# Attention heads of a two-block transformer kernel: where the third and fourth query block's probabilities are transposed, and one product for the meta keys

### What does this kernel compute?

```python
z = n @ w_in[l]                                    # q, k, v, glu, g_att, g_conv
s = jnp.einsum('bqhmd,bkhmd->bhmqk', qb, kf)       # two maps m of 64 dimensions per head
p = jax.nn.softmax(jnp.where(mask, s, NEG_INF), axis=-1)
a = p[:, :, 0] - lam * p[:, :, 1]
o = jnp.einsum('bhqk,bkhe->bqhe', a, vf)           # 128 value dimensions per head
y_att = (_rms(o, subln_w[l]) * (1.0 - lambda_init)) ...
m = jax.nn.sigmoid(g_att) * y_att + jax.nn.sigmoid(g_conv) * y_conv
```

### What was edited?

1. Order of the transposes. `probs(a, 2)` no longer stands between part 2 and part 3; as `probs(b, 2)` it is the first thing in the next step, ahead of `scores(a, 0)`. `probs(b, 3)` moves behind `scores(a, 1)`. On ACT both copies, `copy_probs(b, 2)` and `copy_probs(b, 3)`, stand ahead of `exps(a, 0)`.
2. Meta keys. POOL gathers the 16 meta probabilities of each query block in a tile `pm` of four groups of 32 columns (four copies of 128x16 per head) and repeats the meta values in `vr` (one copy of 128x4x16 per head). One 128x128 transpose of `pm`, in `probs(b, 3)`, replaces the four small ones; one of `vr` replaces that of the values. ACT copies the turned values into the diagonal blocks of `vm` with four copies of 16x128, and `outputs` makes one product of 128 rows and 512 columns out of the four of 16 rows. The meta queries' own probabilities (`pmeta`) are turned with `probs(a, 1)` in place of `probs(a, 0)`, into `aTp`.
3. Columns. Parts 0 and 3 of the heads compute columns 12 to 527 only (48 products of 258 columns instead of 264), and the gating covers four meta columns instead of 16.
4. DVE clears `vm`, `pm`, `vr` and the uncomputed query columns once, at the beginning.

```diff
@@ tiles
-        vtok = at("vtok", [128, TT + 1, 128])
+        vtok = at("vtok", [128, TT, 128])
+        pm = at("pm", [128, TT, 32])
+        vr = at("vr", [128, TT, 32])
-        aTm = at("aTm", [NM, S + NM])
+        aTm = at("aTm", [128, 128])
+        aTp = at("aTp", [NM, NM])
+        vm = at("vm", [128, TT, 128])
@@ POOL
+            for a in range(NH):
+                pool.wait_ge(s_ea, evacuated(2 * (N_HEAD + 2 * a) + (2 if a else 3))[1])
+                if a:
+                    pool.wait_ge(s_at, 5 * (a - 1) + 1)
+                pool.tensor_copy(vr[:, :, 0:NM], qkv[:, a % 2, 2:3, 0:NM].to_broadcast([128, TT, NM])).then_inc(s_vrp, 1)
+                if a:
+                    pool.wait_ge(s_at, 5 * (a - 1) + 5)
+                for t in range(TT):
+                    pool.wait_ge(s_cb, 4 * a + t + 1)
+                    pool.tensor_copy(pm[:, t, 0:NM], prob[:, PO[t]:PO[t] + NM]).then_inc(s_mp, 1)
@@ PE: values
-                tr(psP[1][0:NM, 1, 0:128], qkv[:, a % 2, 2, 0:NM], ident[:]).then_inc(s_at, 1)
+                pe.wait_ge(s_vrp, a + 1)
+                tr(psP[1][:, 1, 0:128], vr[:].rearrange("p t c -> p (t c)"), ident[:]).then_inc(s_at, 1)
@@ PE: probs
-                ins = tr(psP[1][0:NM, 1, 0:128], prob[:, PO[t]:PO[t] + NM], ident[:])
-                if t == 0:
+                if t == 3:
+                    pe.wait_ge(s_mp, TT * a + TT)
+                    ins = tr(psP[1][:, 1, 0:128], pm[:].rearrange("p t c -> p (t c)"), ident[:])
+                if t == 1:
                     ins = tr(psP[1][0:NM, 1, 128:128 + NM], pmeta[:, 0, :], ident[0:NM, 0:NM])
@@ PE: outputs
-                mm(psP[1][0:NM, 1, 0:128], aTm[:, S:S + NM], vtok[0:NM, TT, :], start=True, stop=True)
-                for t in range(TT):
-                    mm(o[t], aTm[:, 128 * t:128 * (t + 1)], vtok[0:NM, TT, :], start=(t == 0), stop=False)
+                mm(psP[1][0:NM, 1, 0:128], aTp[:], vm[0:NM, 0, :], start=True, stop=True)
+                mm(psP[1][:, 0, :], aTm[:], vm[:].rearrange("p t e -> p (t e)"), start=True, stop=False)
@@ PE: part
+                cols = (0, HT) if 0 < q < 3 else (C3, H3)
@@ PE: the steps
                 if b >= 0:
-                    probs(b, 3)
+                    probs(b, 2)
                 if 0 <= a < NH:
                     scores(a, 0)
                     scores(a, 1)
+                if b >= 0:
+                    probs(b, 3)
...
                 part(h, 2)
-                if 0 <= a < NH:
-                    probs(a, 2)
@@ ACT
             def exps(a, t):
                 act.wait_ge(s_ma, 4 * a + t + 1)
+                if a and t == 0:
+                    act.wait_ge(s_mp, TT * a)
...
             def copy_values(a):
                 act.wait_ge(s_at, 5 * a + 1)
-                fn(vtok[:, 0:TT, :], psP[1][:, 0, :].rearrange("p (j e) -> p j e", j=TT), ACT.Copy)
-                fn(vtok[0:NM, TT, :], psP[1][0:NM, 1, 0:128], ACT.Copy).then_inc(s_ac, 1)
+                fn(vtok[:], psP[1][:, 0, :].rearrange("p (j e) -> p j e", j=TT), ACT.Copy).then_inc(s_ac, 1)
+                for t in range(TT):
+                    fn(vm[32 * t:32 * t + NM, t, :], psP[1][32 * t:32 * t + NM, 1, 0:128], ACT.Copy)
...
-                ins = fn(aTm[:, 128 * t:128 * (t + 1)], psP[1][0:NM, 1, 0:128], ACT.Copy)
-                if t == 0:
-                    ins = fn(aTm[:, S:S + NM], psP[1][0:NM, 1, 128:128 + NM], ACT.Copy)
+                if t == 3:
+                    ins = fn(aTm[:], psP[1][:, 1, 0:128], ACT.Copy)
+                if t == 1:
+                    ins = fn(aTp[:], psP[1][0:NM, 1, 128:128 + NM], ACT.Copy)
...
                 if b >= 0:
+                    copy_probs(b, 2)
                     copy_probs(b, 3)
...
                 empty(h, 2)
-                if 0 <= a < NH:
-                    copy_probs(a, 2)
@@ DVE
+            V.memset(qkv[:, :, 0, 0:C3], 0.0)
+            for z in (vm, pm, vr):
+                V.memset(z[:], 0.0)
```

More of the change, by code:

```diff
@@ L331, in program @@
         s_cb = sem("probs_combined")
+        s_mp = sem("meta_probs_gathered")
+        s_vrp = sem("meta_values_repeated")
         s_at = sem("attention_transposed")
@@ L860, in probs @@
                     o = PO[t] + NM + 128 * j
-                    tr(psP[1][:, 0, 128 * j:128 * (j + 1)], prob[:, o:o + 128], ident[:])
-                ins = tr(psP[1][0:NM, 1, 0:128], prob[:, PO[t]:PO[t] + NM], ident[:])
-                if t == 0:
+                    ins = tr(psP[1][:, 0, 128 * j:128 * (j + 1)], prob[:, o:o + 128], ident[:])
+                if t == 3:
+                    pe.wait_ge(s_mp, TT * a + TT)
+                    ins = tr(psP[1][:, 1, 0:128], pm[:].rearrange("p t c -> p (t c)"), ident[:])
+                if t == 1:
                     ins = tr(psP[1][0:NM, 1, 128:128 + NM], pmeta[:, 0, :], ident[0:NM, 0:NM])
@@ L894, in part @@
                         pe.wait_ge(s_ed, evacuated(2 * N_HEAD - 2)[1])
-                    project((psP[0], psS[1], psP[0], psP[1])[q], n, half, X, 0, HT, 2 if q > 1 else None)
+                    project((psP[0], psS[1], psP[0], psP[1])[q], n, half, X, *cols, 2 if q > 1 else None)
                 elif h < NH:
-                    project(psP[0], n, half, X, 0, HT, 1)
+                    project(psP[0], n, half, X, *cols, 1)
                 elif h == NH and q < 3:
@@ L1470, in empty @@
                 elif q == 3:
-                    dst, width, func, scale = yT[:, h, :], HT, ACT.Tanh, 0.5
+                    dst, width, func, scale = yT[:, h, C3:T], H3, ACT.Tanh, 0.5
+                elif q == 0:
+                    dst, width, func, scale = qkv[:, h % 2, 0, C3:T], H3, ACT.Copy, 0.125
                 else:
@@ L1496, in copy_values @@
                 act.wait_ge(s_at, 5 * a + 1)
-                fn(vtok[:, 0:TT, :], psP[1][:, 0, :].rearrange("p (j e) -> p j e", j=TT), ACT.Copy)
-                fn(vtok[0:NM, TT, :], psP[1][0:NM, 1, 0:128], ACT.Copy).then_inc(s_ac, 1)
+                fn(vtok[:], psP[1][:, 0, :].rearrange("p (j e) -> p j e", j=TT), ACT.Copy).then_inc(s_ac, 1)
+                for t in range(TT):
+                    fn(vm[32 * t:32 * t + NM, t, :], psP[1][32 * t:32 * t + NM, 1, 0:128], ACT.Copy)
             def copy_probs(a, t):
                 act.wait_ge(s_at, 5 * a + t + 2)
-                fn(aT[:, 0:t + 1, 128 * t:128 * (t + 1)], psP[1][:, 0, 0:128 * (t + 1)].rearrange("p (j q) -> p j q", j=t + 1), ACT.Copy)
-                ins = fn(aTm[:, 128 * t:128 * (t + 1)], psP[1][0:NM, 1, 0:128], ACT.Copy)
-                if t == 0:
-                    ins = fn(aTm[:, S:S + NM], psP[1][0:NM, 1, 128:128 + NM], ACT.Copy)
+                ins = fn(aT[:, 0:t + 1, 128 * t:128 * (t + 1)], psP[1][:, 0, 0:128 * (t + 1)].rearrange("p (j q) -> p j q", j=t + 1), ACT.Copy)
+                if t == 3:
+                    ins = fn(aTm[:], psP[1][:, 1, 0:128], ACT.Copy)
+                if t == 1:
+                    ins = fn(aTp[:], psP[1][0:NM, 1, 128:128 + NM], ACT.Copy)
                 ins.then_inc(s_ac, 1)
@@ L2099, in gated @@
                 V.scalar_tensor_tensor(yT[:, c, NM:T], yT[:, c, NM:T], 1.0, ps[:, 0, :], ALU.add, ALU.mult)
-                V.scalar_tensor_tensor(yT[:, c, 0:NM], yT[:, c, 0:NM], 1.0, ps[:, 1, 0:NM], ALU.add, ALU.mult).then_inc(s_oy, 1)
+                V.scalar_tensor_tensor(yT[:, c, C3:NM], yT[:, c, C3:NM], 1.0, ps[:, 1, C3:NM], ALU.add, ALU.mult).then_inc(s_oy, 1)
             def centred(first, last):
```

### What does the profiler show before the change?

How to read it: one execution, slowest core, us unless ns; L and a number is a source line. 1 busy time by engine, 2 the same in 40 slices (tenths; PEclk the granted TensorE clock), 3 DMA queues, 4 the chain that set the end, 5 groups by cost and what they waited for, 6 DMA issues and landing times.

```text
span 1569.2 us, 25521 instructions
## 1 busy us (share of the span) xinstructions
PE 1539.3 (98%) x10044; PEld 1374.4 (88%) x10044; DVE 1125.6 (72%) x1586; ACT 661.8 (42%) x1035; POOL 11.4 (1%) x26
## 2 busy tenths in 40 slices
PE   7999999999999999999999999999999999999998
PEld 7998989999999999999988888878778788888887
DVE  5899888888665577777774448897748988787223
ACT  5223455555662443334333434753546333333112
POOL 0000000000000000000000011000000000000000
PEclk9999999999999999999999999999999999999999
DMA  6223212222223233232223243322122233332221
GB/s 176 81 80 93 69 55 54 55 81 55 74 62 108 81 84 105 80 106 81 80 66 111 77 117 86 81 55 68 55 81 81 81 107 97 90 107 94 108 81 54
DMA packets 235294, 131.63 MB, mean 84 GB/s; under 512 B 20920, under 2 KB 228676, under 8 KB 235220
## 3 DMA queue, kind: packets, MB, share of 16 engines
q1 hardware_dynamic: 234836, 130.40, 29.6%
q0 software_dynamic: 384, 0.20, 0.0%
HBM read 128.48 MB, written 2.10 MB: 83 GB/s over the span
## 4 chain that ended last, share of the span: by engine, by line
PE 78%; DVE 15%; ACT 5%; issue 1%; DMA 0%; DVEq 0%; ACTq 0%
PE psP L660 26%; PE psS L660 21%; PE psP L725 8%; DVE conv L2028 6%; PE psP L1333 4%; PE psS L1333 4%; PE psP L682 4%; PE psP L1024 3%; DVE wl L1928 2%; PE psP L1201 1%; ACT wh L1385 1%; PE psS L1201 1%; ACT prob L1488 1%; PE psP L788 1%; PE psP L965 1%
## 5 line engine op out<-in xcount | busy, mean ns | idle before, releaser
L1928 DVE TENSOR_TENSOR wl<-raw,wh 128x2048 fp32r<-128x2048 f32 x124 | 284.1, 2291 | 177.9 <-ACT wh L1385 176.1
L660 PE MATMUL psP<-xh,wh 128*128 128x264 f32 (+2 forms) x1296 | 321.0, 312 | 9.5 <-DVE wl L1928 4.9
L660 PE MATMUL psP<-xl,wh 128*128 128x264 f32 (+2 forms) x1296 | 315.6, 308 | 0.0
L660 PE MATMUL psP<-xh,wl 128*128 128x264 f32 (+2 forms) x1296 | 315.5, 308 | 0.0
L1385 ACT ACTIVATE wh<-raw 128x2048 fp32r<-128x2048 f32 x124 | 236.9, 1911 | 159.8 <-PE psS L1333 74.3
L660 PEld LDWEIGHTS psP<-xh,wh 128*128 128x128 f32 x1296 | 210.6, 190 | 26.7 <-DVE wl L1928 5.5
L660 PEld LDWEIGHTS psP<-xl,wh 128*128 128x128 f32 x1296 | 211.2, 190 | 11.9 <-issue 0.2
L660 PEld LDWEIGHTS psP<-xh,wl 128*128 128x128 f32 x1296 | 210.7, 189 | 11.9
L660 PE MATMUL psS<-xh,wh 128*128 128x258 f32 (+2 forms) x768 | 186.8, 307 | 0.4 <-DVE hT L1957 0.4
L660 PE MATMUL psS<-xh,wl 128*128 128x258 f32 (+2 forms) x768 | 186.0, 307 | 0.0
L660 PE MATMUL psS<-xl,wh 128*128 128x258 f32 (+2 forms) x768 | 185.6, 306 | 0.0
(11 more groups left out here) (457 smaller groups left out, 2428.7 us busy)
## 6 DMA issues: line engine op xcount, KB each, us to landing
raw<-in_w_in_dram SPq DMA_DIRECT2D x76, 512.0 KB, 5.0
raw<-in_w_up_dram SPq DMA_DIRECT2D x44, 512.0 KB, 5.0
raw<-in_ffn_up_dram SPq DMA_DIRECT2D x44, 512.0 KB, 5.0
raw<-in_ffn_down_dram SPq DMA_DIRECT2D x22, 512.0 KB, 4.0
raw<-in_w_out_dram SPq DMA_DIRECT2D x16, 512.0 KB, 4.5
raw<-in_w_down_dram SPq DMA_DIRECT2D x16, 384.0 KB, 3.6
raw<-in_w_down_dram SPq DMA_DIRECT2D x16, 320.0 KB, 4.0
raw<-in_w_conv_out_dram SPq DMA_DIRECT2D x8, 512.0 KB, 5.1
```

The lines of the kernel that those rows point to most:

```text
L660: ins = mm(ps[0:rows, a, 0:nn], W[:, s, half, k, 0:rows], Y[:, k, c0 + a * nn:c0 + (a + 1) * nn], start=(k == 0 and p == 0), stop=(k == KT ...
L1928: V.tensor_tensor(wl[:, n % 2], raw[:, n % 2], wh[:, n % 2].bitcast(f32), ALU.subtract).then_inc(s_lo, 1)
```

### How long did it take before?

| | us |
|---|---|
| median of 3 runs | 1570.96 (1570.03 to 1571.23) |
| profiled execution, its own time | 1571.01 |
| its span | 1569.2 |
| PE busy in the span | 1539.3 (98%) |
| DVE busy | 1125.6 (72%) |
| ACT busy | 661.8 (42%) |
| POOL busy | 11.4 (1%) |
| heads, steps 1 to 9 | from about 140 to 452 in the span |

### What was expected?

A circle of DVE and ACT, 34.44 us a step, was taken to bound the kernel, PE beside it. Terms of +2.3, +0.5, +1.0 and +0.3 gave +4.1 on 1571.0: 1575.1 us, range 1570.5 to 1578.5.

### Did it help?

Change in run time: +0.42%.

The changed kernel takes **1577.36 us** (median of 5 runs, 1576.55 to 1578.07) against 1570.96 (5 runs, 1570.03 to 1572.21) of the kernel before on the same chip: ratio 1.0042, 95% interval 1.0031 to 1.0054. Taken once more it was 1576.18 against 1570.99, ratio 1.0035 (1.0021 to 1.0048). It is slower, by 5 to 6 us (0.35 to 0.42%), as forecast; 1575.1 was the number, 1570.5 to 1578.5 the range.

A forecast was written before the change was run, and what follows sets the result against it.

The forecast's parts named there:

- the rival about POOL's copies: POOL's copies hold up DVE's taps or weight splitting, 0.2 to 0.5 us a step: 1576.5 to 1578.5 us; chance 22%.
- The circle: Chain of waits from one head's first exponentials to the next's, now through PE: 35.13 us against 34.44.
- steps 3 to 6: Middle steps of the heads: 141.76 us against 139.42, so +2.3.
- that copy 0.16: The one ACT copy left behind `exps(a, 2)`, taken as 0.16 us on the circle.
- rival 2: DVE and ACT stay the pace, PE off the circle: about 1568.9 us, 1567.5 with gains in full; chance 15%.
- steps 8 and 9: Last steps of the heads, taken as paced by PE: waits in step 9 less PE savings, +0.3 us.
- back come 0.42 and 0.3: PE savings: 0.42 us from block 2 gone from step 8, 0.3 for its fellow in block 0.
- The transition to step 2: From part 3 to part 0, with no `turn_back` covering the fourth block's copy: 6.61 us against 5.60, +1.0.
- Step 7: Step with the convolution's means besides, 36.97 us before: +0.5, between 0.3 and 0.7.
- One product of 512 columns: PE's meta product replacing four small ones in the outputs: 0.85 us against 1.08, 0.23 less.
- The moves cancel by half: Half of the reckoned 0.69 us a step is real: +1.5 to +2.5, 1572.5 to 1573.5 us; chance 13%.
- The signs I had named: Middle-step chain with PE's parts 2 and 3 and ACT's copies of both blocks; steps about 35.1 and 35.7 us.

The follow-up runs named there:

- The run with the old order: Changed kernel with the third block's transposes back between parts 2 and 3, the fourth's ahead of the scores, ACT's copies likewise: 1569.63 us, ratio 0.9993.
- that block alone moved: Changed kernel with the third block's transposes back between parts 2 and 3, only the fourth's left behind the scores: 1572.49 us, ratio 1.0015.
- the exponentials ahead of the copy: Changed kernel with ACT's first exponentials of the next head ahead of the fourth block's copy: 1576.43 us, ratio 1.0042.
- the doubled copies: Changed kernel with both blocks' transposes in their old places and an extra POOL copy ahead of each of 32 gatherings: 1569.91 us, ratio 0.9996.
- The moved taps: Changed kernel, new order kept, with three of DVE's five convolution taps moved ahead of the wait for ACT's root: 1575.34 us, ratio 1.0030.

### Why was the prediction right?

The mechanism held, and the number is a little luckier than it looks. 1577.36 is above the forecast's own span of 1573.3 to 1576.8; it lies in the range because the range had room for the rival about POOL's copies, which was wrong, and 1.0 us of it is not the change's. The second series, 1576.18, lies in the span.

The circle closed over PE, ACT's emptyings and the copy of the fourth block. Followed once round in the changed kernel, from the first exponentials of step 5 (286.30) to those of step 6 (322.18), it takes 35.88, against 35.13 + 0.62 = 35.75 by the working. Term by term:

- to `lo` and on to the emptying of part 1: 305.61 - 286.30 = 19.31, with the sum 0.62; forecast 4.08 + 7.88 + 2.18 + 0.16 + 4.29 + 0.62 = 19.21;
- to part 2 306.34 - 305.61 = 0.73, to part 3 6.78, part 3 5.88, third block 0.42, scores 1.31: as forecast to 0.01;
- fourth block to the first copy 321.53 - 320.73 = 0.80 (0.74), copies 0.65 (0.67).

**Mis-sized, steps 3 to 6** (+2.3 forecast, +2.78 measured). The failing term is "that copy 0.16". I took it that the one copy left behind `exps(a, 2)` would free ACT after some 0.16 us, as between two copies; but what comes next is the load of the root's table, and that begins only when the copy is over, 0.29 behind its start:

```profile
301.03 0.27 ACT L1527 ACTIVATE aT<-psP 128x128 f32<-128x128 f32 x1
301.32 1.28 ACT L1547 ACT_TABLE_LOAD   x1
```

So the two copies that go save 0.49 - 0.29 = 0.20 and not 0.33. This 0.13 in each of four steps is 0.5, about the whole difference. The run with the old order has the same size: 0.21 a step saved. For rival 2 the prediction took 0.33.

**Mis-sized, steps 8 and 9** (+0.3 forecast, +1.13 measured). The price in step 9 was right: 428.89 - 425.97 = 2.92 us from the end of part 3 to the outputs (2.8 forecast), against 1.5, with the wait of 0.84 for the copy of the third block and 0.26 for that of the fourth:

```profile
425.97 0.49 PE L879 MATMUL psP<-ident,prob 128*128 128x128 f32 x3
427.30 0.63 PE L879 MATMUL psP<-ident,prob 128*128 128x128 f32 x4 [0.84 <-ACT aT L1527]
...
428.89 0.39 PE L890 MATMUL psP<-vm,aTp 16*16 16x128 f32 x2 [0.26 <-ACT aTm L1529]
```

What failed is "back come 0.42 and 0.3" in step 8: its parts take 26.78 us against 26.85, 0.07 less. I called step 8 paced by PE without asking how late ACT arrives in it. ACT's and DVE's work of step 7 now ends later against PE's, and part 1 waits 0.52 for the emptying of another:

```profile
406.90 0.51 PE L677 MATMUL psP<-xh,wh 128*128 128x258 f32 x2 [0.52 <-ACT u L1499]
```

It comes with the fourth block's place: with that block alone moved part 1 waits 0.54, in the old order not at all, and with the exponentials ahead of the copy it is gone too and step 8 takes 32.43 us instead of 33.13.

**Smaller terms.** The transition to step 2 is 6.78 us (6.61 forecast, 5.60 before), but the rest of step 1 gives back 0.44 that I had not counted; together with step 2, 0.84 for 1.0. Part of the 0.44 can be the clock at the beginning of step 1. Step 7: 0.68 for 0.5. One product of 512 columns took 0.96 us and not 0.85, and the twenty products behind it 0.10 less than before, so that 0.22 of the 0.23 came out in sum. The terms together give 4.1 forecast, 5.43 measured in the heads.

**The rivals.** POOL's copies hold up DVE: no, shown by the doubled copies. The circle doesn't close over PE: no, shown by the order undone, which would then have changed nothing. The -3.5 to -2.0 that it promised for the savings is what the old order would bring at its upper end: 0.7 as measured, about 2.2 without the slow stretch in step 2. The moves cancel by half: no.

**The signs I had named.** Steps of about 35.1 and 35.7 are 35.28 and 35.76 to 35.88. The chain has PE's part 3 and ACT's copies, but for part 2 it goes over DVE's taps, `maxima(a, 3)` and `exps(a, 3)` to the emptying: both ways end at the same time (312.4 us). The moved taps decided between them: the step did not get shorter, so PE's part 2 is as long a way.

### What carries over to other kernels?

A gap that an engine must spend waiting is free room for short work, and what is taken out of it is paid for where it goes; moving PE's transposes out of such a gap and behind the scores made ACT's first exponentials wait for PE, and a circle that PE had only accompanied went through it. When two engines' circles are within 2% of each other, a saving on one alone shows only in part: count both before dropping it, and shorten both together (0.83 and 0.45 us apart, 2.25 together, over four steps). Before a microsecond is given to the change, profile the same kernel twice and read the granted clock in stretches of a few us: 1.0 us here belonged to the execution, and 1.5 us of one comparison to 3.4 us at the lower clock.

### What did the runs show of the hardware?

- A copy on POOL that meets DVE's 2.29 us splitting of two SBUF tiles is held until that has ended: 2.04 to 2.35 us for 128x64, otherwise 0.28 to 1.1; 2.25 for 128x16, otherwise 0.20, or 0.66 beside a tap. DVE's instructions beside POOL's copies kept their length, 754 ns a tap and 2.29 us a splitting.
- On ACT a table load starts after the end of the copy ahead of it (0.29 us for a copy of 0.27), where the three copies ahead of the load in the kernel before took 0.49 in all.
- A loop of 512-column products with PE never idle ran at 11.15 or at 11.20 us a chunk, at the same granted clock of 1.00, from one execution to the next of the same kernel.
- PE's granted clock was 0.50, the lower level, for 3.4 us in three profiles of the heads, with 1.00 before and behind. In two of them it fell within 0.8 us after a wait of 1.9 us for ACT, and 264-column products then took 0.22 us each instead of 0.12; in the third it fell 1.9 us behind a wait of 0.8 us. The step got 1.5 to 1.6 us longer. At the beginning of the heads, where PE waited 3.8 to 3.9 us for `lo`, it was 0.50 in all thirteen profiles, for 3.4 to 5.9 us of part 0. What decides whether it falls is not shown.
